# A hybrid attention encoder layer: stores of the first stage in GpSimd's queue, with a third staging buffer

### Which function is being tuned?

```python
h = rmsnorm(x, g_norm)                         # 16 meta tokens + 2048 frames, 1024 wide
proj = jnp.einsum('btd,de->bte', h, w_in)
(q_a, ckv, q_i, k_i, w_i, g_a, q_b, k_b, v_b, g_b, q_c, k_c, v_c, g_c) = jnp.split(proj, _SPLIT_AT, axis=-1)
ckv = rmsnorm(ckv, kv_norm_g)
# A: index scores of q_i and k_i choose 256 keys of ckv; B: window attention; C: stick-breaking attention
y = jnp.concatenate([y_a * silu(g_a), y_b * silu(g_b), y_c * silu(g_c)], axis=-1)
return x + jnp.einsum('bte,ed->btd', y, w_out)
```

### What was edited?

The stores of the projections, and the reload of `qi` between them, leave the sync queue for GpSimd's. The sync queue keeps the loads of weights and tokens, the latents and the first key weights. The staging buffers become three. The reload of `qi` comes one tile later in the list and waits for the stores of all three buffers. The two transposing steps read the buffer of the tile that is two before them.

```diff
-    RING, STAGES = 2, 2
+    RING, STAGES = 2, 3
...
-            def store(u):
...
-                elif what == "evac":
-                    if i == QUERIES_STORED:
-
-                        sp.wait_ge(stored[(i - STAGES) % STAGES], stored_value[i - STAGES])
-                        load_queries(sp, scr["q_i"][1], qi, qi_in)
-                    store(i)
-                elif what == "cev":
-                    if i == len(pairs) - 2:
-
-                        sp.dma_start(key_raw[:], t["w_key"][0]).then_inc(key_in, 16)
+                elif what == "cev" and i == len(pairs) - 2:
+                    sp.dma_start(key_raw[:], t["w_key"][0]).then_inc(key_in, 16)
+                if what == "cev":
                     store_latents(i)
...
+        @block.gpsimd
+        def _(pool):
+            def store(u):
+                name, m, _ = own[u]
+                if not stores.get(name, 1):
+                    return
+                pool.wait_ge(hi_out, u + 1)
+                if two_parts[u]:
+                    pool.wait_ge(lo_out, lows[u + 1])
+                st, signal = stage[:, u % STAGES], stored[u % STAGES]
+                if name in ("q_i", "q_c", "q_b"):
+                    for part in range(2):
+                        two = scr[name][:, m, part] if name == "q_c" else scr[name][:, part, 2 * m:2 * m + 2]
+                        dst = two.rearrange("b k d q -> (k d) b q")
+                        pool.dma_start(dst, st[:, part, 0:MINE].rearrange("p (b q) -> p b q", b=GROUPS)).then_inc(signal, 16)
...
+            for what, i in script:
+                if what == "evac":
+                    if i == QUERIES_STORED:
+
+                        for u in range(i - 2 * STAGES + 1, i - STAGES + 1):
+                            pool.wait_ge(stored[u % STAGES], stored_value[u])
+                        load_queries(pool, scr["q_i"][1], qi, qi_in)
+                    store(i)
...
-                bank, src = ps[:, 4 + u % RING, :], stage[:, u % STAGES, 0]
+                bank, src = ps[:, 4 + u % RING, :], stage[:, (u - RING) % STAGES, 0]
```

More of the change, by code:

```diff
@@ L414, in _ @@
                 sp.wait_ge(stored[u % STAGES], stored_value[u])
+        @block.gpsimd
[13 more added lines that the diff above has]
+                        pool.dma_start(dst, st[:, part, 0:MINE].rearrange("p (b q) -> p b q", b=GROUPS)).then_inc(signal, 16)
+                elif name == "k_b":
+                    pool.dma_start(scr["k_b"].rearrange("t k d n -> (k d) t n"), st).then_inc(signal, 16)
+                elif name == "v_rows":
+                    pool.dma_start(scr["v_b"][0:N_META, :], v_rows[0:N_META, 0, :]).then_inc(signal, 16)
+                    pool.dma_start(scr["v_b"][N_META:, :].rearrange("(r p) d -> p r d", p=P), v_rows[:, 1:, :]).then_inc(signal, 16)
+                elif name == "q_a":
+                    pool.dma_start(scr["q_a"][m], st[:, 0, 0:MINE]).then_inc(signal, 16)
+                else:
+                    pool.dma_start(scr["gate"][:, :, m, :].rearrange("b p q -> p b q"),
+                                 st[:, 0, 0:MINE].rearrange("p (b q) -> p b q", b=GROUPS)).then_inc(signal, 16)
+            for what, i in script:
[5 more added lines that the diff above has]
+                    store(i)
         @block.tensor
```

### Where does the old version spend its time?

The page is one execution under the profiler, slowest core; times in us unless marked ns, Lnnn a source line. Parts: engine busy times, 40 slices in busy tenths (PEclk is TensorE's granted clock), DMA queues, the critical chain, the costliest instruction groups (busy, mean ns, idle before and its releaser), DMA issues. The chain is left out here.

```text
span 718.7 us, 11557 instructions; the slowest of 8 cores (704.7 to 718.7 us)
## 1 busy us (share of the span) xinstructions
PE 632.4 (88%) x4427; PEld 563.5 (78%) x4427; DVE 422.0 (59%) x707; ACT 344.5 (48%) x657; POOL 79.5 (11%) x49
## 2 busy tenths in 40 slices
PE   2877998997777999999999999799978989998695
PEld 1876998997766899999688888677766879887584
DVE  4562564547734735799999937286754535343443
ACT  4442563646644644144443125366655847556241
POOL 0000000000001220101204414120040410000000
PEclk9988998999986999999999999899999999999898
DMA  8999675614232272223225885999600200000351
GB/s 217 257 218 249 191 202 183 192 54 151 83 96 66 59 182 102 77 96 100 78 70 157 212 194 145 217 234 272 146 29 0 89 30 2 2 1 1 130 193 59
DMA packets 92789, 90.50 MB, mean 126 GB/s; under 512 B 8927, under 2 KB 82063, under 8 KB 91326
## 3 DMA queue, kind: packets, MB, share of 16 engines
q1 hardware_dynamic: 92734, 89.76, 45.0%
HBM read 66.18 MB, written 22.50 MB: 123 GB/s over the span
## 5 line engine op out<-in xcount | busy, mean ns | idle before, releaser
L465 PE MATMUL p_ps<-h_hi 128*128 128x256 f32 (+1 forms) x240 | 72.8, 303 | 13.8 <-DVE p_stage L669 6.5
L465 PE MATMUL p_ps<-h_lo,h_hi 128*128 128x256 f32 (+1 forms) x240 | 70.9, 295 | 0.0
L465 PE MATMUL p_ps<-h_hi,h_lo 128*128 128x256 f32 (+1 forms) x240 | 70.2, 292 | 0.0
L1583 DVE TENSOR_TENSOR_SCAN m_rem<-m_rem,key_raw 128x1024 f32<-128x1024 f32 x16 | 36.6, 2287 | 45.4 <-ACT m_rem L1536 45.4
L465 PEld LDWEIGHTS p_ps<-h_hi 128*128 128x128 f32 x240 | 48.0, 200 | 15.6 <-issue 12.3
L980 PE MATMUL b_ps<-h_hi,m_w_hi 128*128 128x416 f32 (+1 forms) x160 | 56.5, 353 | 0.4 <-DVE m_stage L1206 0.4
L1159 DVE TENSOR_SCALAR_CACHE_REDUCE plain_ki<-plain_first_keys,b_mids 128x2064 f16<-128x2064 f32 x24 | 56.5, 2355 | 0.0
L980 PE MATMUL b_ps<-h_lo,m_w_hi 128*128 128x416 f32 (+1 forms) x160 | 56.3, 352 | 0.0
L980 PE MATMUL b_ps<-h_hi,m_w_lo 128*128 128x416 f32 (+1 forms) x160 | 56.2, 352 | 0.0
L980 PE MATMUL b_ps<-m_w_hi,h_hi 128*128 128x512 f32 (+1 forms) x136 | 53.4, 392 | 1.3 <-DVE m_stage L1206 1.3
L980 PE MATMUL b_ps<-m_w_lo,h_hi 128*128 128x512 f32 (+1 forms) x136 | 53.9, 397 | 0.0
(11 more groups left out here) (255 smaller groups left out, 1521.5 us busy)
## 6 DMA issues: line engine op xcount, KB each, us to landing
p_xt<-in_x SPq DMA_DIRECT2D x16, 512.0 KB, 6.6
plain_h_hi<-in_w_own SPq DMA_DIRECT2D x15, 512.0 KB, 6.5
plain_h_lo<-in_w_own SPq DMA_DIRECT2D x15, 512.0 KB, 6.9
s_k_c<-m_stage SPq DMA_DIRECT2D x32, 208.0 KB, 2.3
h_hi<-s_k_c SPq DMA_DIRECT2D x12, 516.0 KB, 16.8
key_raw<-in_w_key SPq DMA_DIRECT2D x8, 512.0 KB, 4.7
s_v_c<-plain_h_lo SPq DMA_DIRECT2D x16, 256.0 KB, 2.7
plain_h_lo<-s_v_c SPq DMA_DIRECT2D x16, 256.0 KB, 3.5
```

Source lines behind the costliest of these rows:

```text
L465: ins = nc.tensor.matmul(out, w, h, start=k == 0 and j == 0, stop=k == KT - 1 and j == 2)
L1583: nc.vector.tensor_tensor_scan(upper[:, ::-1], upper[:, ::-1], hidden[:, ::-1], 1.0, ALU.mult, ALU.max).then_inc(upper_done, 1)
```

### How fast was the old version?

| | before |
|---|---|
| median of 3 runs | 718.29 us |
| lowest and highest | 716.76 and 720.07 us |
| the profiled execution | 720.42 us, span of its slowest core 718.7 us |
| spans of the 8 cores | 704.7 to 718.7 us |
| busy: TensorE, VectorE, ScalarE, GpSimd | 632.4, 422.0, 344.5, 79.5 us |

### What was predicted before the run?

It took the first stage as DMA-heavy, with at most 17.8 us to gain: 11.1 us of TensorE gaps plus about 5.3 and 1.4 us of clock. Counting a good third, 6.3 us, it predicted 712 us, between 703 and 720 us.

### What happened to the run time?

New time over old: 0.9947, so faster.

| | before | after |
|---|---|---|
| median | 719.44 us (6 runs) | 715.22 us (6 runs) |
| lowest | 716.76 us | 712.48 us |
| ratio, 95% interval | | 0.9947 [0.9923, 0.9972] |
| the profiled execution's own time, its span | 720.42, 718.7 us | 715.06, 713.1 us |
| spans of the 8 cores, their mean | 704.7 to 718.7, 711.9 us | 701.3 to 713.1, 706.9 us |

The kernel is 0.53% faster, 3.8 us of 719.4, with an interval of 2.0 to 5.5 us. A few executions, in which some cores were granted a lower clock, are left out of every ratio here but not of the medians given beside them, and as the profiled one of the kernel with three buffers in the sync queue is such a one, only its cores 0, 1, 6 and 7 (clock 0.960 to 0.963) are read.

A forecast was written before the change was run, and what follows sets the result against it.

The forecast's parts named there:

- The longest gap comes from the 12.54 us stall of ScalarE, both buffers being taken: First stage, 20 to 80 us: TensorE's longest gap starts in the sync queue, ScalarE standing 12.54 us for a q_c store.
- VectorE then writes the low part late, and TensorE waits for it, 6.5 us in three waits: First stage, after ScalarE's stall: VectorE's low part comes late and costs TensorE 6.5 us in three waits.
- Loads no longer stand behind waits for evictions, and stores no longer queue behind 512 KB loads: First stage, sync queue: two of three things the change removes, with no separate size given.
- A third buffer lets ScalarE run one product further: First stage, staging buffers: the last of three things named, ScalarE running one product further, with no separate size.
- the three things named: First stage: loads freed from waits for evictions, stores freed from queueing behind 512 KB loads, a third buffer for ScalarE.
- the sum: First stage: at most 17.8 us, from 11.1 us of TensorE gaps plus about 5.3 and 1.4 us of clock.
- Part of the stall stays, as the stores still follow the reload in one queue: First stage, GpSimd's queue: q_c stores still follow the query reload, so part of the 12.54 us stays.
- 6.3 us, a good third of 11.1 us of gaps and 6.7 us of clock: First stage: expected gain 6.3 us, a good third of the 17.8 us possible, with DMA at 0.95 in the worst stretch.
- What is gained in the stage reaches the end: First stage to kernel end: TensorE is busy to the stage's end, so its gain should reach the end.
- GpSimd could be slow to issue, twenty-odd two-part stores land 0.5 us later, and the time is 724 us: First stage, opposite case: late stores hold ScalarE, adding 6 us; chance of slower by over 0.5% 0.14.

### Why was the prediction right in its range and partly wrong in its reasons?

**The main cause, with its number.** The gain comes from one stall of ScalarE per core that is gone. About 47 us into the kernel ScalarE needs a staging buffer whose q_c store is under way while the reload of the index queries, 1 MB, shares the DMA engines. It stood 12.54 us on the profiled core, and the longest such wait was 10.4 us in the mean over the cores (on one core of eight the profile puts 10.8 us at this place down to TensorE). While ScalarE stands, it doesn't split the next weights, and TensorE waits for their low part: 4.57 us on the profiled core, 3.2 us in the mean. That wait of TensorE is 0 on every core read of the four kernels without the stall, and 2.2 to 3.2 us in the mean of the three with it.

What took the stall away is the setting of three staging buffers. Alone, with all stores, loads and the reload left in the sync queue, it takes the kernel to 0.9959 of the time before [0.9933, 0.9984], while the move to GpSimd's queue alone, with two buffers, makes it 1.0029 [1.0013, 1.0046]. The whole change stands at 0.9947 [0.9923, 0.9972], 3.8 us of 719.4 us. The setting does two things at once: it gives a third buffer, and it starts the reload one tile later, behind one more q_c store. With it alone in place, that store had landed (48.1 to 52.9 us) before ScalarE's next copy (50.8 to 53.7 us) on all four cores read, so there the later reload was enough. With the whole change it landed 1.6 to 3.2 us after the copy on five of the eight cores, so there the third buffer had a part at this place too. The third buffer kept ScalarE from a wait of 2.3 to 4.5 us one tile further on, an estimate from the landing of the next store. How much of the 0.41% each brings is open, as the two were not run apart. With two buffers and the reload put behind the last store, the stage ended at 196.1 us, like with the change (195.7 us; before 201.4 us), though 16.5 us of short waits for stores were still there.

**Step by step.**

- *The longest gap comes from the 12.54 us stall of ScalarE, both buffers being taken.* Right: it is the wait of 4.57 us that ended at 63.48 us.
- *VectorE then writes the low part late, and TensorE waits for it, 6.5 us in three waits.* This step failed: it names the wrong wait. The longest of the three, 4.44 us, began at 44.86 us, before the stall, which began at 47.63 us. It came from VectorE, which normalised two token tiles first, and after the change the same three waits still come to 6.4 us (6.2 and 5.3 us in the means over the cores). What the stall cost TensorE was the wait for the low part of the next weights. TensorE's waits on other engines fell from 12.9 to 9.2 us in the mean, 3.2 us of it by that one wait.
- *Loads no longer stand behind waits for evictions, and stores no longer queue behind 512 KB loads.* This step failed too: both were counted as gains, and with two buffers neither was one. The move to GpSimd's queue alone is 2.1 us slower, and ScalarE's waits for stores were 28.4 us instead of 26.5 us. With only the reload moved to GpSimd's queue, issued 8 us ahead of the q_c store, ScalarE still stood 11.30 us for that store. The Trainium skill says under "Issuing engines are not separate DMA queues" (DMA: Bandwidth & Descriptors) that transfers started by the scalar, sync or GpSimd engine run on the same 16 DMA engines and interleave, and that several issuers save only the time to initiate them. The traces of both runs agree: the longest wait was 10.1 and 10.3 us, against 10.4 us before. Whether the other queue adds something once there are three buffers is open: the ratios 0.9947 and 0.9959 overlap, and on the four cores read of both the stage ended at 195.3 us with it and at 197.9 us without.
- *A third buffer lets ScalarE run one product further.* Of the three things named this is the only one in the part that paid alone, but not by itself: that the reload comes a tile later with it was in no term of the sum. The stall was also worth less than its length: at the same place ScalarE then stands 6.33 us for TensorE, so 12.54 - 6.33 = 6.2 us were taken from it on the profiled core. TensorE is late there because it paused 4.5 us for VectorE's low part of the product, which comes after the normalising of two token tiles in VectorE's order; that pause was there in every trace read at this place (4.4 to 4.5 us). In the kernel before with the reload late, where the stall was gone and the pause was not, the granted clock of 40 to 60 us was still between 0.83 and 0.91 on every core.
- *Part of the stall stays, as the stores still follow the reload in one queue.* Wrong in its reason: at this place no store wait was left with three buffers, in either queue. What the reload cost instead was a wait for weight loads that moved beside it, one of which took 15.8 us to land: ScalarE's waits for weight loads rose from 3.5 to 9.1 us per core. With the reload put late they were 3.5 us again, and that kernel stood at 0.9907 [0.9884, 0.9930].
- *6.3 us, a good third of 11.1 us of gaps and 6.7 us of clock.* The gain was 3.8 us, so this term was too large by 2.5 us. The third was chosen and not worked out, so that it came within a factor of two is partly luck. The sum was read from the slowest core of one execution, whose last own product came at 154.7 us where the mean of the eight was 147.3 us. That core's stage ended 9.3 us earlier after the change, the mean core's 5.7 us. In the mean, TensorE's gaps from 20 to 80 us fell from 9.4 to 6.2 us; the other 2.4 of the 5.7 us are, as an estimate, mostly clock, whose mean from 60 to 80 us rose from 0.91 to 0.99.
- *What is gained in the stage reaches the end.* Nearly: 5.7 us at the stage's end, 5.0 us in the mean span of the same two executions.
- *GpSimd could be slow to issue, twenty-odd two-part stores land 0.5 us later, and the time is 724 us.* The traces show 12 such stores in 24 transfers, and 6 us is 12 times 0.5 us. Each transfer took 0.71 us of GpSimd to issue, and q_i stores landed in 5.1 us against 4.7 us on the profiled core. With three buffers ScalarE still waited once for a q_i store, 3.6 us on that core; with two the kernel was 2.1 us slower. That the late landings are the cause of these 2.1 us is argued, not isolated.

The forecast of 712 us, between 703 and 720 us, held with 715.22 us. It was carried by the part of the change that it named last, and in part by a move of the reload that it didn't count.

### What carries over to other kernels?

When a buffer's owner waits for a store, first ask what the store shares the DMA engines with, and only then in which queue it stands: another queue left a wait of 10.4 us at 10.3 us, while another time for the 1 MB beside it removed it. When one number is raised, look at what else hangs on it: the number of buffers also set the place of that 1 MB. Count of such a stall only what stands above the next engine's own lateness, here 6.2 of 12.5 us, follow it to the wait of the engine that sets the time, here 4.6 us, and read it from several cores, since the slowest core of one execution shows the largest one. A row of many short waits can be worth little: with 16.5 us of them the stage ended as early as with the change, and 1.3 us later than with 3.3 us of them.

### What did the runs show of the hardware?

- A transfer issued by GpSimd took an even 0.71 us there (705 to 874 ns for the q_i stores), where the same stores issued by the sync queue took 0.36 to 2.07 us. GpSimd's busy time rose by 31.3 us, and no other engine's busy time moved by more than 3.0 us.
- The time to issue one 512 KB weight load in the sync queue was 0.54 us at 54.91 us and 7.02 us at 56.33 us of the changed kernel. The DMA share was 0.57 from 50 to 56 us and 1.03 while the second was being issued. That the full DMA engines held the queue is the nearest reading; no run isolates it.
- A 512 KB weight load issued between the two halves of the 1 MB reload landed after 15.8 us, where others landed in about 7 us in the same stretch of the kernel before.
